# Softmax mixers: one-pass mask and maximum, probabilities turned by a scaled identity, head outputs formed turned

**Profile.** How to read it: one execution, slowest core, us unless ns; L and a number is a source line. 1 busy time by engine, 2 the same in 40 slices (tenths; PEclk the granted TensorE clock), 3 DMA queues, 4 the chain that set the end, 5 groups by cost and what they waited for, 6 DMA issues and landing times.

```text
span 2904.1 us, 31265 instructions
## 1 busy us (share of the span) xinstructions
PE 2011.6 (69%) x10230; PEld 1325.3 (46%) x10230; DVE 1802.1 (62%) x3293; ACT 886.0 (31%) x1426; POOL 1023.5 (35%) x1073
## 2 busy tenths in 40 slices
PE   7999401556248553477500558998899999998998
PEld 5557100112123121232100115887788778887887
DVE  3566999506870746933599204667676677655765
ACT  3434200001210010311000003556465555564555
POOL 1003676775674674655777671001000000000000
PEclk9999755668568887688655668999899999998999
DMA  8797999999999999999999996665156556542664
GB/s 316 243 338 232 397 409 409 409 410 409 409 408 409 402 409 409 392 368 409 409 410 410 409 409 220 188 182 168 46 179 187 177 162 187 173 153 77 184 188 141
DMA packets 237517, 860.00 MB, mean 296 GB/s; under 512 B 27326, under 2 KB 27812, under 8 KB 237148
## 3 DMA queue, kind: packets, MB, share of 16 engines
q0 software_dynamic: 147456, 536.94, 46.6%
q1 hardware_dynamic: 88028, 318.85, 33.1%
q10 hardware_dynamic: 1920, 2.82, 0.3%
HBM read 857.43 MB, written 1.05 MB: 296 GB/s over the span
## 4 chain that ended last, share of the span: by engine, by line
PE 45%; DMA 22%; DVE 15%; issue 8%; POOL 6%; ACT 2%; DVEq 1%; ACTq 0%; SPq 0%; POOLq 0%
PE ps L1741 11%; DMA sb_arena<-in_peer_v,sb_arena 11%; PE ps L1754 8%; DVE sb_arena L2952 7%; DMA sb_arena<-in_peer_u,sb_arena 6%; PE ps L1743 6%; POOL sb_arena L893 5%; PE ps L996 5%; PE ps L1500 3%; DMA sb_mod<-in_peer_v,sb_arena 2%; PE ps L1241 2%; PE ps L1449 2%; PE ps L1094 1%; DVE sb_kvmod L2952 1%; DVE sb_mod L2952 1%
## 5 line engine op out<-in xcount | busy, mean ns | idle before, releaser
L710 DVE TENSOR_TENSOR sb_w_lo<-sb_w,sb_w_hi 128x1024 fp32r<-128x1024 f32 (+2 forms) x387 | 457.4, 1212 | 208.7 <-ACT sb_w_hi L696 208.3
L1741 PE MATMUL ps<-sb_xT,sb_w_hi 128*128 128x512 f32 x1408 | 502.0, 399 | 0.0
L2952 DVE CUSTOM_DVE_ANT_0 sb_arena<-sb_arena,ps 128x1024 f32<-128x1024 f32 x384 | 455.9, 1219 | 61.1 <-DMA sb_arena<-in_peer_u,sb_arena 52.5
L696 ACT ACTIVATE sb_w_hi<-sb_w 128x1024 fp32r<-128x1024 f32 (+2 forms) x397 | 399.0, 1040 | 184.8 <-DMA sb_w<-in_ffn 89.0
L893 POOL DMA_INDIRECT sb_arena<-in_peer_v,sb_arena x384 | 367.7, 958 | 167.8 <-issue 101.6
L893 POOL DMA_INDIRECT sb_arena<-in_peer_u,sb_arena x384 | 363.5, 947 | 175.8 <-DVE sb_arena L2952 88.4
L1500 PE MATMUL ps<-sb_arena 128*32 128x512 f32 x1536 | 265.4, 823 | 190.4 <-DMA sb_arena<-in_peer_v,sb_arena 190.4
L1743 PE MATMUL ps<-sb_xT,sb_w_lo 128*128 128x256 f32 x1408 | 395.6, 281 | 0.0
L1741 PEld LDWEIGHTS ps<-sb_xT,sb_w_hi 128*128 128x128 f32 x1408 | 265.1, 188 | 65.1 <-issue 0.7
L1743 PEld LDWEIGHTS ps<-sb_xT,sb_w_lo 128*128 128x128 f32 x1408 | 266.5, 189 | 3.1
L1500 PEld LDWEIGHTS ps<-sb_arena 128*32 128x32 f32 x1536 | 56.4, 132 | 390.2 <-issue 390.2
(11 more groups left out here) (476 smaller groups left out, 3449.3 us busy)
## 6 DMA issues: line engine op xcount, KB each, us to landing
sb_w<-in_ffn SPq DMA_DIRECT2D x264, 512.0 KB, 3.5
sb_w<-in_ada_w SPq DMA_DIRECT2D x77, 512.0 KB, 6.1
sb_w<-in_peer_w_q SPq DMA_DIRECT2D x48, 512.0 KB, 8.3
sb_w<-in_kv_w SPq DMA_DIRECT2D x32, 512.0 KB, 8.7
sb_w<-in_fox_w_in SPq DMA_DIRECT2D x24, 512.0 KB, 3.2
sb_w<-in_ma_w_vo SPq DMA_DIRECT2D x16, 512.0 KB, 6.3
sb_w<-in_sb_w_q SPq DMA_DIRECT2D x16, 512.0 KB, 13.3
sb_w<-in_sb_w_out SPq DMA_DIRECT2D x16, 512.0 KB, 13.3
```

Source lines behind the costliest of these rows:

```text
L696: nc.scalar.activation(columns_of(st, q, WH[:, pos % RING, :]), columns_of(st, q, W[:, pos % RING, :]), ACT.Copy).then_inc(hi_ready, 1)
L710: e.tensor_tensor(lo, w, hi.bitcast(F32), ALU.subtract).then_inc(lo_ready, 1)
L1741: mm(PS[:, bank, :].rearrange("p (x s) -> p x s", x=2), w[0][:, k, :], XTB[:, k, :, :], start=k == 0, stop=k == KD - 1, skip_group_check=True)
L2952: v.tensor_tensor_reduce(out=x, in0=x, in1=PS[:, 0:2, :].rearrange("p a b -> p (a b)"), scale=1.0, scalar=0.0, op0=ALU.mult, op1=ALU.add, ...
```

**Timings so far.**

- Median of 3 runs: 2905.66 us (2903.99 to 2908.07)
- Span of the profiled execution: 2904.1 us
- PE busy: 2011.6 us (69%)
- DVE busy: 1802.1 us (62%)
- ACT busy: 886.0 us (31%)
- POOL busy: 1023.5 us (35%)
- DMA: mean 296 GB/s
- Chain that ended last, by engine: PE 45%, DMA 22%, DVE 15%, issue 8%, POOL 6%, ACT 2%
- MLA `attend`: first scores to start of the projection: 2035.8 to 2083.4 us
- FoX `attend`: its first scores to start of the projection: 2614.2 to 2651.6 us

**Task.**

```python
def attend(qi, i, c_qi):
    logits = jnp.einsum('bqhd,bkhd->bhqk', qi, k).astype(jnp.float32) * scale
    if c_qi is not None:
        logits = logits + c_qi[:, :, :, None] - c_k[:, :, None, :]
    q_pos = i * Q_BLOCK + jnp.arange(Q_BLOCK)
    mask = k_pos[None, :] <= q_pos[:, None]
    logits = jnp.where(mask[None, None], logits, -jnp.inf)
    probs = jax.nn.softmax(logits, axis=-1)
    return jnp.einsum('bhqk,bkhd->bqhd', probs.astype(v.dtype), v)

return o.reshape(b, s, MLA_HEADS * MLA_V) @ w_o
```

**Change tried.** It acts on both `attend` stages. Mask and maximum of a group are taken by eight calls of `tensor_tensor_reduce` (one for each head and query block) in place of two additions and two reductions, and the sign is put on with the small multiplication behind them. The turning of a block of probabilities is a matrix product with the identity, whose rows are multiplied by the reciprocals of the row sums; these scaled identities, 128x512 for each group and query block, are made by GpSimd for the first three groups and by VectorE for the last. All copies of turned blocks are on VectorE, into a layout that has both query blocks of a head side by side. The product with the values takes the values as the stationary operand (128x64), two heads in the two halves of the output's partitions, so that its result is already turned; the division into `H` and the second turning fall away, and each group's result has a PSUM bank of its own. The order of the work on ScalarE and VectorE behind the exponentials is changed too: ScalarE splits three weight tiles before all four output chunks, VectorE splits the first of them before the copies of group 2 and the others at the end.

```diff
...
-        def copied_by(i):
-            return 1 if i >= 3 else 0
-        def copies_of(i):
-            return sum(copied_by(n) == copied_by(i) for n in range(i + 1))
+        HEADS_BANK = (2, 5, 6, 7)
+        scaled_ident = [MOD[:, (4 + n) * D:(5 + n) * D].rearrange("p (h n) -> p h n", n=P) for n in range(2)]
+        def factor_rows(e, g, t, rsum):
+            heads = slice(t * HG, (t + 1) * HG)
+            return e.tensor_tensor(scaled_ident[g % 2][:, heads, :], ident[:, :].unsqueeze(1).to_broadcast([P, HG, P]),
+                                   rsum[:, heads].unsqueeze(2).to_broadcast([P, HG, P]), ALU.mult)
+        def turned_probs(st, g):
+            x = st["probT"][g % 2]
+            both = x[:, 0:HG * S].rearrange("p (h n) -> p h n", n=S)
+            late = x[:, HG * S:HG * (S + P)].rearrange("p (h n) -> p h n", n=P)
+            return both, late
...
+            def attend(st):
+                for g in range(AH // HG - 1):
+                    _, _, rsum = soft_small(g)
+                    if g >= 2:
+                        pool.wait_ge(SEM["probsT_ready"], at(st, "probsT_ready", 3 * (g - 1)))
+                    for t in range(NT):
+                        pool.wait_ge(SEM["row_sums"], at(st, "row_sums", 2 * g + t + 1))
+                        factor_rows(nc.gpsimd, g, t, rsum).then_inc(SEM["row_factors"], 1)
             for st in STAGES:
...
                     weave(st)
+                elif st["kind"] == "attend":
+                    attend(st)
                 elif st["kind"] == "mla_in":
...
-                    for n in range(3):
+                    prob, factor = st["probs"][g], scaled_ident[g % 2]
+                    early = prob[:, 0:HG * P].rearrange("p (h n) -> p h n", n=P)
+                    late = prob[:, HG * P:HG * (P + S)].rearrange("p (h n) -> p h n", n=S)
+                    for n, (t, src) in enumerate(((0, early), (1, late[:, :, 0:P]), (1, late[:, :, P:S]))):
                         i = 3 * g + n
-                        pe.wait_ge(SEM["exp_ready"], at(st, "exp_ready", 2 * g + (1 if n == 0 else 2)))
+                        if g < AH // HG - 1:
+                            pe.wait_ge(SEM["row_factors"], at(st, "row_factors", 2 * g + t + 1))
+                        else:
+                            pe.wait_ge(SEM["last_factors"], at(st, "last_factors", t + 1))
                         if i >= 2:
-                            pe.wait_ge(SEM[f"probsT_taken{copied_by(i - 2)}"],
-                                       at(st, f"probsT_taken{copied_by(i - 2)}", copies_of(i - 2)))
-                        for c in range(4):
-                            ins = tr(PS[:, 3 + i % 2, c * P:(c + 1) * P], st["probs"][g][:, (4 * n + c) * P:(4 * n + c + 1) * P],
-                                     ident[:, :])
+                            pe.wait_ge(SEM["probsT_taken"], at(st, "probsT_taken", i - 1))
+                        for h in range(HG):
+                            ins = mm(PS[:, 3 + i % 2, h * P:(h + 1) * P], src[:, h, :], factor[:, t * HG + h, :],
+                                     start=True, stop=True)
                         ins.then_inc(SEM["probsT_ready"], 1)
...
-                    probT = st["probT"][g % 2]
-                    for i in range(3 * g, 3 * g + 3):
-                        pe.wait_ge(SEM[f"probsT_taken{copied_by(i)}"], at(st, f"probsT_taken{copied_by(i)}", copies_of(i)))
-                    if g == 0:
-                        pe.wait_ge(SEM["scores_taken"], at(st, "scores_taken", 3))
-                    if g >= 2:
-                        pe.wait_ge(SEM["pv_taken"], at(st, "pv_taken", g - 1))
-                    for h in range(HG):
-                        hh = g * HG + h
-                        o = lambda t: PS[:, g % 2, t * 256 + h * AV:t * 256 + (h + 1) * AV]
-                        mm(o(0), probT[:, h * P:(h + 1) * P], v(0, hh), start=True, stop=True)
-                        late = 4 * P + h * S
-                        mm(o(1), probT[:, late:late + P], v(0, hh), start=True, stop=False)
-                        ins = mm(o(1), probT[:, late + P:late + S], v(1, hh), start=False, stop=True)
+                    both, late = turned_probs(st, g)
+                    pe.wait_ge(SEM["probsT_taken"], at(st, "probsT_taken", 3 * g + 3))
+                    pe.wait_ge(SEM["scores_taken"], at(st, "scores_taken", 3 if g == 0 else 4))
+                    for pair in range(HG // 2):
+                        at_ = pair * S
+                        for s in range(NT):
+                            for odd in range(2):
+                                h, rows = 2 * pair + odd, slice(odd * AV, (odd + 1) * AV)
+                                ins = mm(PS[rows, HEADS_BANK[g], at_ + s * P:at_ + S], v(s, g * HG + h),
+                                         (late if s else both)[:, h, :], start=s == 0, stop=s == 1, skip_group_check=True)
                     ins.then_inc(SEM["pv_ready"], 1)
-                def heads_out(g):
-                    pe.wait_ge(SEM["pv_taken"], at(st, "pv_taken", g + 1))
-                    if g:
-                        pe.wait_ge(SEM["chunk_lo"], at(st, "chunk_lo", g))
-                    for c in range(2):
-                        for t in range(NT):
-                            ins = tr(PS[:, 2, c * S + t * P:c * S + (t + 1) * P],
-                                     H[:, t, (2 * g + c) * P:(2 * g + c + 1) * P], ident[:, :])
-                    ins.then_inc(SEM["chunk_turned"], 1)
...
                     scores(st, g)
-                probs_turned(0)
-                probs_turned(1)
-                values(0)
-                pe.wait_ge(SEM["scores_taken"], at(st, "scores_taken", 4))
-                probs_turned(2)
-                values(1)
-                heads_out(0)
-                probs_turned(3)
-                values(2)
-                heads_out(1)
-                values(3)
-                heads_out(2)
-                heads_out(3)
+                for g in range(AH // HG):
+                    probs_turned(g)
+                    values(g)
...
-                def copied(g):
-                    for n in range(3):
-                        i = 3 * g + n
-                        if copied_by(i) == 0:
-                            act.wait_ge(SEM["probsT_ready"], at(st, "probsT_ready", i + 1))
-                            f(st["probT"][g % 2][:, n * TW:(n + 1) * TW], PS[:, 3 + i % 2, :], ACT.Copy
-                              ).then_inc(SEM["probsT_taken0"], 1)
                 def heads_out(g):
-                    act.wait_ge(SEM["chunk_turned"], at(st, "chunk_turned", g + 1))
-                    f(XT[0][:, 2 * g:2 * g + 2, :], PS[:, 2, :].rearrange("p (a b) -> p a b", b=S), ACT.Copy
+                    act.wait_ge(SEM["pv_ready"], at(st, "pv_ready", g + 1))
+                    f(XT[0][:, 2 * g:2 * g + 2, :], PS[:, HEADS_BANK[g], :].rearrange("p (a b) -> p a b", b=S), ACT.Copy
                       ).then_inc(SEM["chunk_hi"], 1)
-                copied(0)
                 for g in range(st["begun"], AH // HG):
                     exps(st, g)
-                heads_out(0)
                 ahead(st)
-                for g in range(1, AH // HG):
+                for g in range(AH // HG):
                     heads_out(g)
...
                 dve.wait_ge(SEM["scores_ready"], at(st, "scores_ready", g + 1))
-                early = prob[:, 0:TW].rearrange("p (h n) -> p h n", n=P)
-                late = prob[:, TW:3 * TW].rearrange("p (h n) -> p h n", n=S)
-                tt(early, PS[:, b0, :].rearrange("p (h n) -> p h n", n=P),
-                   causal[:, P:S].unsqueeze(1).to_broadcast([P, HG, P]), ALU.add)
-                tt(late, PS[:, b0 + 1:b0 + 3, :].rearrange("p a (h n) -> p (a h) n", n=S),
-                   causal[:, :].unsqueeze(1).to_broadcast([P, HG, S]), ALU.add)
-                dve.drain().then_inc(SEM["scores_taken"], 1)
-                v.tensor_reduce(out=nmax[:, 0:HG], in_=early, axis=AX.X, op=ALU.max, negate=True)
-                v.tensor_reduce(out=nmax[:, HG:2 * HG], in_=late, axis=AX.X, op=ALU.max, negate=True)
+                for h in range(HG):
+                    for t, (a0, src, mask) in enumerate((
+                            (h * P, PS[:, b0, h * P:(h + 1) * P], causal[:, P:S]),
+                            (HG * P + h * S, PS[:, b0 + 1 + h // 2, h % 2 * S:(h % 2 + 1) * S], causal[:, :]))):
+                        k = t * HG + h
+                        ins = v.tensor_tensor_reduce(out=prob[:, a0:a0 + (t + 1) * P], in0=src, in1=mask, scale=1.0,
+                                                     scalar=-HUGE, op0=ALU.add, op1=ALU.max, accum_out=nmax[:, k:k + 1])
+                ins.then_inc(SEM["scores_taken"], 1)
                 dve.drain()
                 x = nmax.rearrange("p (t h) -> p t h", t=NT)
-                tt(x, x, rs[:, 32:64].rearrange("p (t h) -> p t h", t=NT)[:, :, g * HG:(g + 1) * HG], ALU.mult
-                   ).then_inc(SEM["max_ready"], 1)
```

(66 more changed lines are left out.)

**After the run.** Faster: a run takes 0.63% less time than it did.

The changed kernel takes 2888.43 us (median of 4 runs, 2885.96 to 2891.82) where the kernel before took 2904.82 us: 16.4 us less, a ratio of 0.9937 with a 95% interval of 0.9925 to 0.9949. The span of the profiled execution fell from 2904.1 to 2888.1 us, and TensorE's mean granted clock over the span was 0.827 before and 0.839 after.

A forecast was written before the change was run, and what follows sets the result against it. TensorE was taken to bound the MLA tail and the stages behind. Projections starting about 10 us (MLA) and 9 us (FoX) earlier, plus 1 us, gave 20 us; less 3 for GpSimd and clock, 2889 us, range 2877 to 2900.

The forecast's parts named there:

- its main term: Both attend stages: fewer waits and shorter VectorE passes start the projections earlier, 20 us in sum before deductions.
- a slower clock: Taken off the 20 us gain: 3 us for GpSimd's work and a slower TensorE clock together.
- TensorE bounds the tail of MLA: MLA attend: TensorE works from the first turned block almost to the projection, 36 us; exponentials end 20 us before it.
- the waits of the second turning: Both attend stages: no division and second turning with two hand-overs per group; part of the 20 us, not sized alone.
- TensorE's work stays about the same: Behind the scores of each attend stage: 150 to 190 units against 160, no gain of its own.
- The doubling of the turns: In attend, turns become full products and should cost twice as much; the 48 turns were 48 instructions.
- the overlap of the two halves: Value products in attend use two halves of the array's columns and overlap, as four narrow tiles side by side did.
- The terms of VectorE and GpSimd: Per attend group: VectorE about 1.3 us less; GpSimd makes two scaled identities, 1.6 us each, keeping pace but delaying the first turn.
- The starts of the projection: Projection starts about 10 us earlier in MLA and 9 us in FoX, where 1 us more comes from the stage before.
- The way to a slower kernel: Half clock throughout, no overlap: 40 us instead of 36 in both stages, plus GpSimd waits, 2913 us; slower by over 0.2%: 0.05.

**Why the prediction hit the time, and which step of it missed.**

The forecast was 2889 us in a range of 2877 to 2900, and the measured median is 2888.4 us, so time and direction came out. The account behind it did not, in its main term, and the close hit is luck: two errors of opposite sign cancelled.

**The main cause is TensorE's clock, and the prediction had it as a cost.** It put the whole gain, 20 us, into fewer waits and shorter VectorE passes and took off 3 us for GpSimd and a slower clock. Yet the kernel before, with nothing of the change in it but with constant products put into TensorE's idle waits, fell from 2904.7 to 2892.9 us (11.8 us, interval of the ratio 0.9938 to 0.9969), which is 72% of the 16.4 us that the change gained. In the two mixers and their projections (from the first score product to the last product of the projection) it is 13.4 of 20.6 us, 65%. There the kernel before ran 44.3 us at a granted clock of 0.50, and with the filled waits none; the changed kernel has 6.2 us left. The rows that the prediction read held this already: 46 instructions in 9.8 us at 0.50, 57 in 7.8 us at 0.94. It took the clock as given where it should have asked how many microseconds the half clock cost.

**What in the change holds the clock is shown only in part.** Its full products, in place of transposes, do much of it: the kernel before with its transposes exchanged for full products, all else alike, had 13.2 us at half clock instead of 44.3, and the changed kernel with transposes by the plain identity (and no division by the row sums) had 20.7 us instead of 6.2. But that same kernel with transposes is down from 44.3 to 20.7 us without turning by full products, so the rest of the change does much of it too, and the two overlap. In time the full products gained nothing: in the kernel before they took 2907.5 us, the same as without them (31.1 us less at half clock and 128 instructions more came out even), and the changed kernel was no slower with transposes, 2881.9 us against 2888.4. A rival, that the shorter idle waits of the change do it, isn't borne out by the first wait: with mask and maximum in two passes TensorE idled 4.38 us instead of 1.25 us ahead of the first turn of MLA, and the clock was back after 3.7 us; the half clock in both mixers grew only from 6.2 to 10.5 us. The two exchanges (13.2 against 44.3 us, and 20.7 against 6.2 us) don't separate the kind of instruction from there being half as many transposes. Transposes did run at full clock too, in the kernel before from 2067.6 to 2070.3 us (1.00).

**That TensorE bounds the tail of MLA, 36 us, was right,** but only because it ran most of it at half clock (25.0 us of the 36, by the stretches above; the mean is 0.65). At full clock the same work left waits: in the kernel before with the filled waits there were 2.2 us of idle time on the last output, in this chain (start us, us, what):

```profile
2071.33 1.13 DVEq L3276
2072.46 2.27 DVE sb_w_lo L710 x2
2074.73 0.11 DVE sb_small L3275
2074.84 0.07 issue
2074.91 0.42 DVE sb_h L3279
2075.34 0.33 DVEq L3282
2075.67 0.12 issue
2075.79 0.70 DVE sb_xT L3297
2076.49 0.14 issue
2076.62 0.63 PE ps L1715 x4
```

VectorE first splits two weight tiles of the projection (L710, 2.27 us), then divides the last group into `H` (L3279), and only then TensorE turns it (L1715). From the last value product (2072.4 us) to the projection (2077.0 us) that is 4.6 us, in FoX again. Half of it is the splitting, which a new order of VectorE's work might move away without turned outputs; no run tries that. In the changed kernel, which splits those tiles later, the chain goes from the last value products straight into the projection:

```profile
2076.26 1.52 PE ps L1720 x16
2077.78 1.35 PE ps L1017 x5
```

**That the waits of the second turning are worth something was right, their size was not.** With TensorE's waits filled in both kernels, at full clock, the change is worth 9.4 us in the mixers by the traces (117.4 to 108.0) and 5.1 us by the medians, not 20. Of the 9.4, the one-pass mask gives 2.7 (117.4 to 114.7 us). The other 6.7 are the rest of the change together: the tail above (4.6 us in each mixer) and other waits of the kernel before fall away, and two waits are new. The first turn waits 1.25 us in each mixer for its scaled identity, and ahead of each group's value products TensorE waits 0.78 us for the last copy, 6.2 us over the eight groups, as the change turns and multiplies group by group where the kernel before had other work in between. These terms weren't measured one by one.

**That TensorE's work stays about the same was right.** 96 turns at 0.124 us (16 in 1.98 us on the chain) and 64 value instructions in 4 x 1.52 us are 18.0 us a stage at full clock; before it was 160 instructions of 0.11 us, 17.6 us. The doubling of the turns (48 to 96 instructions) and the overlap of the two halves were both as forecast: with both heads of a pair in one half of the output's partitions a group's value products took 2.81 us instead of 1.52.

**The terms of VectorE and GpSimd were near.** Mask and maximum fell from 3.91 to 2.64 us a group, from start to start, 1.3 us as was said. A scaled identity took GpSimd 1.04 us where 1.6 was said, from a nearby row of the same shape.

**The starts of the projection were near, for the wrong reason.** From the first scores of `attend` to the projection MLA fell from 47.3 to 37.0 us (10 was said) and FoX from 37.0 to 29.9 us (9 was said); the projections themselves, for which nothing was said, took 3.2 us less. The clock, put down as part of a loss of 3 us, gave 11.2 us in the mixers, and the waits and shorter passes, put at 20 us, gave 9.4.

**The way to a slower kernel,** half clock throughout and no overlap of the halves, needed both, and neither came: the halves overlap (1.52 us a group against 2.81), and 6.2 us are left at half clock.

**What to carry to other kernels.**

Where the granted clock of a stretch is 0.50, price that first. Two value instructions (L1699) of the kernel before took 0.43 us at 0.50 and 0.22 us at full clock, so half of TensorE's 38.4 us busy at half clock, 19.2 us, was the estimate of what the clock could give back at most; 13.4 came. Filling the idle waits with constant products measured it in one run without touching the algorithm. A gain that comes from the clock may be had more cheaply than by a rewrite, here 11.8 of 16.4 us. Full products in place of transposes left less time at half clock here (13.2 against 44.3 us, 6.2 against 20.7), but they were twice the instructions, and in time the two came out even or slightly against them (a ratio of 1.0006 in the kernel before; 2888.4 against 2881.9 us), so try both. Once the clock is up, look at the chain behind the last product of a stage: everything in the change but the one-pass mask, with the second turning, its hand-overs and the order of the weight splits, was worth 6.7 us there. And when a forecast comes out, compare its terms with the traces before you trust it.

**What the runs showed of the hardware.**

- With the same idle waits (2.6 and 1.4 us) ahead of the turns of MLA TensorE stayed 13.5 us at half clock where it transposed, and 3.1 us where it made full products. While at half clock it was busy with transposes and 64 columns wide products from 2054.4 to 2064.2 us almost without a gap (9.76 of 9.80 us).
- The same full products were at half clock for 3.7 us after an idle wait of 4.38 us and for 6.8 us after one of 2.68 us, in one kernel.
- Products with a stationary operand of 64 columns, in the two halves of the output's partitions, took 0.095 us an instruction on average (16 in 1.52 us) and 0.176 us with all of them in one half (16 in 2.81 us); two consecutive products for the same half didn't undo the overlap (1.57 us head by head). A load of 64 columns took 0.137 us at the median in both kernels, one of 128 columns in the turns of the changed kernel 0.192 us.
- A 128x512 multiplication of two broadcast operands took GpSimd 1.04 us; one with an operand of full size took it 1.58 us.
